# Moving two low-part subtractions of the output weights behind the last attention scans, and one up-projection ahead of a transpose

## The chip, the cores and the metric

The kernel runs on the 8 cores of one Trainium2 chip. Each core computes 256 of the 2048 tokens by itself; the cores exchange nothing. The metric is the time of the slowest core on the device, in microseconds (us). The median before the change is 568.03 us.

## The reference

One layer of a decoder trunk on x of 2048 tokens by 1024 channels, all in float32:

```
h = RMSNorm(x);  proj = h @ w_in
y_a = chunked spatial gating (4 heads),  y_b = stick-breaking attention (8 heads),  y_c = causal pooling mixer
y = per-head RMSNorm(concat(y_a, y_b, y_c))        # 16 heads of 64
x = x + y @ w_o
h = RMSNorm(x);  z = h @ w_up  ->  causal depthwise conv of width 3  ->  silu(g) * u  ->  @ w_down
x = x + that;  final RMSNorm
```

The change lies at the joint of three stages: the end of the attention, the product `y @ w_o`, and the start of `h @ w_up`.

## The kernel before

Every engine has a hand-written program. Engines wait for each other by semaphores, and each engine works strictly in the order in which its program is written, so the code's order sets everything.

**Split products.** A float32 product is made of three fast ones. A matrix is split in a high part (a rounded copy, by ScalarE) and a low part (matrix minus high part, by VectorE or GpSimd); `split_products` (lines 219 to 221) multiplies high by high, low by high and high by low. So each weight block of 128x1024 goes through four hands: SyncE loads it (`wo_raw`, `up_raw`), ScalarE makes the high part (`high_o`, `high_up`), VectorE or GpSimd the low part (`low_o`, `low_up`), TensorE multiplies.

**The weights of the output product.** `w_o` has eight such blocks, dc = 0 to 7. There are two raw buffers, `wo_raw[dc % 2]`. SyncE loads blocks 0 and 1 early and then waits before block dc until the low part of block dc-2 is made (`wo_ready(sp, dc - 2)`), since the low part is the last reader of the raw buffer. ScalarE's `high_o(dc)` waits for the transfer of block dc.

**The end of the attention.** Attention runs in units; the last key tile, T = 0, has nine: `step` 0 to 8 counts them (one for the halo, eight single heads), and steps 9 to 12 are the tail of the pipeline. For a unit n, TensorE makes scores (`scores`), ScalarE two sigmoids (`gates`), VectorE two scans (`scan`, lines 1434 and 1436), GpSimd the weighing (`weigh`, line 862), two steps later TensorE turns it (`turn`, line 1920), ScalarE and VectorE split it (`high_att`, `low_att`, line 1453), and four steps later TensorE multiplies with v (`multiply_v`, line 1939) and VectorE adds the result (`add_y`, line 1480). `multiply_v` for one head waits for `add_y` of the head before, as both use the bank `y_acc`.

**Between attention and output product.** VectorE spreads the inverse root means of the heads (`spread_heads`, lines 1603 and 1604), TensorE transposes them (`turn_heads`, line 2084), VectorE multiplies (`norm_y`, line 1609), ScalarE and VectorE split y (`high_y`, line 1199, and `low_y`, line 1614). The attention heads reach `y_t` through `join_heads` (TensorE, line 2049) and `copy_b` (ScalarE, line 1170). `sum_heads` (TensorE, line 2062) sums the squares that `square_y` (ScalarE, lines 1184 and 1185) makes. `output(dc, ats)` is TensorE's share of `y @ w_o`; it begins with `output(0, range(0, 2))`, then `sum_heads(3)`. On ScalarE the order at this place is

```
square_y(2), high_o(2), high_o(3), copy_b(2), high_y(0), high_y(1), copy_b(3), square_y(3), high_y(2), ...
```

so `high_y(0)`, on which the first matmul of `y @ w_o` waits, stands behind the transfers of the blocks 2 and 3.

**The second norm.** TensorE's order is `up(0)`, `sum_last` (sum of squares over the partitions, line 2177), `up(1)`, then four small transposes (line 2228) that wait for `spread2_done`, then `up(2)` and on. `up(i)` is the up-projection of one block of 128 columns, 24 matmuls of 128x260. The factor that these transposes spread is made by VectorE (mean, lines 1738 and 1739), GpSimd (power, lines 996 and 997), VectorE (copies, lines 1741 and 1742); behind the transposes ScalarE copies the result to `rstd2` (line 1274), and every later step of the convolution (`scale_z`, `last_tap`, `taps`) needs it. The weights of `up(i)` for i of 5 and more come from ScalarE's `high_up(i)`, which stands between the convolution's operations, and from GpSimd's `low_up(i)` (line 986).

Of the kernel before, what the change touches and what calls it, by code (L numbers as in the profile page):

```python
# [40 lines left out]
NF = DFF // P  # L41
# [63 lines left out]
def v_job(J):  # L105
    T, part = NT - 1 - J // 4, J % 4
    return (T, part - 2, 2 * (J // 4) + part - 2) if part >= 2 else None
# [25 lines left out]
def job_before(n):  # L133

    for J, half in half_jobs(n - 1):
        if half:
            return J
    return None
# [22 lines left out]
def x_step(n):  # L161

    T, s = step_in_tile(n)
    return (T - 2, s) if T is not None and T >= 2 else (None, None)
# [217 lines left out]
def build(nc, io):  # L382
    m = memory(nc)
    with ExitStack() as ctx:
# [620 lines left out]
        def _(act):  # L1005
# [181 lines left out]
            def high_o(dc):  # L1187
                act.wait_ge(wo_loaded[dc % 2], 16 * (dc // 2 + 1))
                if dc == 2:

                    act.wait_ge(sgu_done, 2)
                if dc >= WORING:
                    act.wait_ge(wo_done, dc - WORING + 1)
                act.activation(wo_hi[dc % WORING][:], m["wo_raw"][:, dc % 2].rearrange("p (k d) -> p k d", k=KD), ACT.Copy).then_inc(wo_high, 1)
# [6 lines left out]
            for n in range(NU + AV_LAG):  # L1201
                J = job_before(n)
                if J is not None and v_job(J):
                    high_v(J)
                if n < NU:
                    gates(n)
                X, s = x_step(n)
                if n == 1:
                    keep_rms(NT - 2)
                if J is not None and k_job(J):  # L1210
                    high_k(J)
                step = last_step(n)
                if step in (9, 10):
                    copy_b(step - 9)
                if TURN_LAG <= n < NU + TURN_LAG:
                    high_att(n - TURN_LAG)
                for Y, q in x_quarters(n):
                    high_x(Y, q)
                for b in range(BPT):
                    if X is not None and s == square_step(X, b):  # L1220
                        square_tokens(X, b)
                for Y in range(NT - 2):
                    if n == turn_step(Y):
                        keep_rms(Y)
                if step == 5:
                    scale_c()
                if step == 6:
                    act.wait_ge(yc_done, 2)
                    square_y(0)
                if step == 7:  # L1230
                    act.wait_ge(ya_done, 2)
                    square_y(1)
                if step in (6, 7):
                    high_o(step - 6)
                if step == 10:
                    act.wait_ge(yb_copied, 2)
                    square_y(2)
                if step in (11, 12):
                    high_o(step - 9)
# [106 lines left out]
        def _(dve):  # L1346
# [251 lines left out]
            def spread_heads(g):  # L1598
                cols, w = group_cols(g), 2 * len(GROUPS[g])
                dve.wait_ge(head_pow, g + 1)  # L1600
                if g:
                    dve.wait_ge(head_bc, GROUPS[g].start)
                dve.tensor_copy(m["head_spread"][:, 0:NBLK, 0:w], m["y_stat"][:, 1, 0:NBLK, cols].unsqueeze(3).to_broadcast([P, NBLK, w, HD])).then_inc(head_spread_done, 1)
                dve.tensor_copy(m["head_spread"][0:NHALO, NBLK, 0:w], m["y_stat"][0:NHALO, 1, NBLK, cols].unsqueeze(2).to_broadcast([NHALO, w, HD])).then_inc(head_spread_done, 1)
# [22 lines left out]
            def low_o(dc):  # L1627
                dve.wait_ge(wo_high, dc + 1)
                dve.tensor_tensor(wo_lo[dc % WORING][:], m["wo_raw"][:, dc % 2].rearrange("p (k d) -> p k d", k=KD),
                                  wo_hi[dc % WORING][:].bitcast(F32), ALU.subtract).then_inc(wo_split, 1)  # L1630

            for n in range(NU + AV_LAG):
                if n == AV_LAG:

                    dve.wait_ge(pooled_done, 2)
                T, s = step_in_tile(n)
                X, _ = x_step(n)
                sums = sums_of(n - AV_LAG) if n >= AV_LAG else []
                J = job_before(n)
                if J is not None:  # L1640
                    if k_job(J):
                        scale_k(J)
                    else:
                        low_v(J)
                if sums:
                    add_y(sums[0])
                if n < NU:
                    scan(n)
                    if weighed_in_bank(n):
                        weigh(n)  # L1650
                    if n == LAST[T] and T:
                        mark_queries(T - 1)
                if TURN_LAG <= n < NU + TURN_LAG:
                    low_att(n - TURN_LAG)
                if len(sums) > 1:
                    add_y(sums[1])
                folded = n - AV_LAG - 1
                if 0 <= folded < NU and UNITS[folded][0] == HALF and UNITS[folded][1]:
                    fold_y(UNITS[folded][1])
                if n == 0:  # L1660
                    square_means_v()
                if n == 6:
                    norm_v()
                if n == 7:
                    gain_v()
                if X is not None and s == mean_step(X):
                    mean_tokens(X)
                if X is not None and s == mean_step(X) + 1:
                    spread_rms(X)
                step = last_step(n)  # L1670
                if step == 6:
                    gate_a(0)
                    gate_a(1)
                if step in (7, 8):
                    head_means(step - 7)
                if step in (7, 9):
                    low_o((step - 7) // 2)
                if step == 11:
                    spread_heads(0)
                if step == 12:  # L1680
                    head_means(2)
            dve.wait_ge(gains_loaded, 64)
# [131 lines left out]
        def _(pe):  # L1814
# [290 lines left out]
            for n in range(NU + AV_LAG):  # L2105
# [29 lines left out]
                step = last_step(n)  # L2135
# [87 lines left out]
            up(0)  # L2223
            sum_last(x2_squared, x2_summed, 64, len(BLOCK_ROWS))
            up(1)
            pe.wait_ge(spread2_done, 2)
            for b, w in enumerate(BLOCK_ROWS):
                mm = pe.transpose(own_block(y_acc[:, 0:TOK], b), m["x2_spread"][:, b] if b < NBLK else m["x2_spread_halo"][:, b - NBLK], ident[0:w, 0:w])
            mm.then_inc(bc2_done, 1)
            for i in range(2, 2 * NF):  # L2230
                up(i)
                if i == 4:
                    pe.wait_ge(x2_done, KD)
                    pe.wait_ge(rstd2_done, 1)
                    turn_residual(0, 0)
                    pe.wait_ge(mean2_done, 3)
                    turn_residual(0, 1)
# [96 lines left out]
```

## Time and profile before

| | before |
|---|---|
| median of 3 runs | 568.03 us (567.87 to 585.3) |
| profiled execution, device time | 565.57 us |
| its slowest core, first to last instruction | core 5, 563.8 us |
| the other cores | 559.4 to 563.1 us |
| TensorE busy (matmuls) | 547.9 us (97%) |
| VectorE busy | 393.2 us (70%) |
| ScalarE busy | 315.8 us (56%) |
| GpSimd busy | 286.3 us (51%) |

The profile is of one execution; times in it are in us from the start of a core's span. Engines are PE (TensorE), DVE (VectorE), ACT (ScalarE), POOL (GpSimd) and SP (SyncE, which issues the transfers here). A row of a timeline has the start, the duration, the engine, the line of code, the operation, output and inputs, and in brackets the idle time ahead of it and who ended that. Names are without their numbers. "PEclk" is TensorE's granted clock, where 1.00 is 2.4 GHz and 0.50 is 1.2 GHz.

### The profile page before, as it was taken

The numbers are of one execution on the slowest core, as the hardware profiler recorded it, in microseconds if no ns is written. First come the engines' busy times: TensorE is split into PE (matmuls) and PEld (weight loads), VectorE is DVE, ScalarE is ACT, GpSimd is POOL, SyncE is SP. The second block draws the span as 40 slices with busy tenths as digits, with TensorE's granted clock in tenths as the row PEclk, the third lists the DMA queues.
The fourth block names the chain that finished last, engine by engine and source line by source line (L and its number), as shares of the span: only waits on it lengthen the run. The fifth ranks groups of instructions, "written<-read, shape, count | busy, mean of one in ns | idle before, by whom it ended". The sixth has DMA issues, their size and how long they took to land.

```text
span 563.8 us, 10593 instructions; the slowest of 8 cores (559.4 to 563.8 us)
## 1 busy us (share of the span) xinstructions
PE 547.9 (97%) x3858; PEld 510.1 (90%) x3858; DVE 393.2 (70%) x668; ACT 315.8 (56%) x599; POOL 286.3 (51%) x306
## 2 busy tenths in 40 slices
PE   7999999999999999999999999989999999999995
PEld 7898999999989899998998979989999999988884
DVE  2979969796666788677568976875667776765502
ACT  5777585354545565565455754656666677545402
POOL 4642578351514356483644454757887898600000
PEclk9999999999999999999999979989999999999999
DMA  8986855443342515134043133845665766136601
GB/s 221 327 269 175 202 140 140 118 116 109 89 136 76 149 40 149 38 76 114 1 113 121 44 101 128 283 150 187 221 216 162 231 189 197 58 106 230 223 2 75
DMA packets 35459, 80.68 MB, mean 143 GB/s; under 512 B 6480, under 2 KB 15056, under 8 KB 35280
## 3 DMA queue, kind: packets, MB, share of 16 engines
q1 hardware_dynamic: 35264, 79.74, 47.6%
q8 instruction: 31, 0.51, 0.4%
q10 hardware_dynamic: 144, 0.26, 0.1%
q14 instruction: 20, 0.16, 0.1%
HBM read 68.97 MB, written 1.05 MB: 124 GB/s over the span
## 4 chain that ended last, share of the span: by engine, by line
PE 81%; DVE 6%; issue 5%; ACT 3%; POOL 2%; DMA 2%; SPq 1%; POOLq 0%; DVEq 0%; ACTq 0%
PE proj L219 12%; PE proj L221 12%; PE proj L220 12%; PE turned L219 5%; PE turned L221 5%; PE turned L220 5%; PE z L219 4%; PE z L221 4%; PE z L220 4%; PE z L1899 3%; PE turned L1920 3%; PE y_acc L1939 2%; DMA w_raw<-in_w_first 2%; PE y_acc L1936 1%; DVE wq_lo L1358 1%
## 5 line engine op out<-in xcount | busy, mean ns | idle before, releaser
L219 PE MATMUL proj<-x_hi,wk_hi 128*128 128x256 f32 x256 | 74.4, 291 | 0.8 <-DVE wk_lo L1358 0.8
L986 POOL TENSOR_TENSOR up_lo<-up_raw,up_hi 128x1024 fp32r<-128x1024 f32 x28 | 67.2, 2406 | 15.1 <-ACT up_hi L1258 14.9
L220 PE MATMUL proj<-x_lo,wk_hi 128*128 128x256 f32 x256 | 72.4, 283 | 0.0
L221 PE MATMUL proj<-x_hi,wk_lo 128*128 128x256 f32 x256 | 72.3, 283 | 0.0
L856 POOL COPY carry<-keep 128x2 f32<-128x2 f32 (+1 forms) x56 | 10.5, 187 | 95.3 <-DVE keep L1434 52.5
L219 PE MATMUL proj<-wv_hi,x_hi 128*128 128x512 f32 x128 | 52.3, 408 | 0.0
L219 PEld LDWEIGHTS proj<-x_hi,wk_hi 128*128 128x128 f32 x256 | 48.8, 191 | 1.4 <-DVE wk_lo L1358 1.1
L221 PE MATMUL proj<-wv_hi,x_lo 128*128 128x512 f32 x128 | 50.1, 391 | 0.0
L220 PE MATMUL proj<-wv_lo,x_hi 128*128 128x512 f32 x128 | 50.0, 391 | 0.0
L220 PEld LDWEIGHTS proj<-x_lo,wk_hi 128*128 128x128 f32 x256 | 48.9, 191 | 0.0
L221 PEld LDWEIGHTS proj<-x_hi,wk_lo 128*128 128x128 f32 x256 | 48.8, 191 | 0.0
L812 POOL TENSOR_TENSOR x_lo<-x_raw,x_hi 128x512 fp32r<-128x512 f32 x30 | 38.8, 1296 | 19.4 <-ACT x_hi L1036 19.4
L1453 DVE TENSOR_TENSOR att<-turned,att 128x512 fp32r<-128x512 f32 x48 | 32.3, 673 | 13.2 <-ACT att L1108 13.2
L862 POOL TENSOR_TENSOR gate<-keep,gate 128x512 f32<-128x512 f32 (+1 forms) x36 | 41.0, 1140 | 0.0
L1097 ACT ACTIVATE gate<-z 128x512 f32<-128x512 f32 (+1 forms) x36 | 20.6, 571 | 36.1 <-PE z L1899 33.8
L986 POOL TENSOR_TENSOR up_lo<-up_raw_more,up_hi 128x1024 fp32r<-128x1024 f32 x13 | 33.3, 2564 | 8.0 <-ACT up_hi L1258 8.0
L219 PE MATMUL z<-x_hi,up_hi 128*128 128x260 f32 x128 | 36.4, 284 | 0.0
L220 PE MATMUL z<-x_lo,up_hi 128*128 128x260 f32 x128 | 36.1, 282 | 0.0
L221 PE MATMUL z<-x_hi,up_lo 128*128 128x260 f32 x128 | 36.1, 282 | 0.0
L1002 POOL TENSOR_TENSOR x_stat<-x_stat,minus_half 128x1 f32<-128x1 f32 x2 | 1.1, 558 | 68.0 <-DVE x_stat L1784 68.0
L1480 DVE TENSOR_TENSOR y_sb<-y_sb,y_acc 128x260 f32<-128x260 f32 x56 | 23.3, 416 | 16.4 <-PE y_acc L1939 13.7
L838 POOL TENSOR_TENSOR k_lo<-k_raw,k_hi 128x512 fp32r<-128x512 f32 x16 | 21.8, 1363 | 22.1 <-ACT k_hi L1064 22.0
(377 smaller groups left out, 1906.0 us busy)
## 6 DMA issues: line engine op xcount, KB each, us to landing
up_raw<-in_w_up SPq DMA_DIRECT2D x30, 512.0 KB, 3.9
wd_raw<-in_w_down SPq DMA_DIRECT2D x22, 512.0 KB, 4.5
x_raw<-in_x_tiles SPq DMA_DIRECT2D x28, 256.0 KB, 3.0
x_tok<-in_x_tokens SPq DMA_DIRECT2D x14, 512.0 KB, 3.9
up_raw_more<-in_w_up SPq DMA_DIRECT2D x14, 512.0 KB, 3.8
w_raw<-in_w_first SPq DMA_DIRECT2D x11, 512.0 KB, 9.6
k_t<-k_hi SPq DMA_DIRECT2D x32, 128.0 KB, 2.4
k_t<-k_lo SPq DMA_DIRECT2D x32, 128.0 KB, 2.4
```

The costliest lines, as they stand in the source:

```text
L219: pe.matmul(out, sh, mh, start=first and i == 0, stop=False)
L220: pe.matmul(out, sh, ml, start=False, stop=False)
L221: mm = pe.matmul(out, sl, mh, start=False, stop=last and i == n - 1)
L812: pool.tensor_tensor(x_low(X)[:, ks, 0:w], x_raw(X, q), x_high(X)[:, ks, 0:w].bitcast(F32), ALU.subtract).then_inc(xlo_done, 1)
L838: pool.tensor_tensor(low[:], k_raw(e)[:], high[:].bitcast(F32), ALU.subtract).then_inc(k_split, 1)
L862: pool.tensor_tensor(g, m["keep"][0:r, n % RING, 0:w, 1:TW + 1], g, ALU.mult).then_inc(weighted, 1)
L986: pool.tensor_tensor(m["up_lo"][:, i % 4], up_raw(i).rearrange("p (k f) -> p k f", k=KD), m["up_hi"][:, i % 4].bitcast(F32), ALU.subtract) ...
L1097: act.activation(m["gate"][0:r, n % RING, 0:w], zz, ACT.Sigmoid).then_inc(gate_done, 1)
L1453: dve.tensor_tensor(att_columns(r, 1, own), turned[r % 2][:].rearrange("p (c t) -> p c t", t=P), att_columns(r, 0, own).bitcast(F32), ALU. ...
L1480: dve.tensor_tensor(y_h, y_h, y_acc[:, 0:TOK], ALU.add).then_inc(y_added, 1)
L1899: mm = pe.matmul(out, m["q_t"][:, h, a, own], k_t[T % 2][:, h], start=a == 0, stop=a == 1)
L1920: mm = pe.transpose(bank[:, (2 * c + x) * P:(2 * c + x + 1) * P], gate[:, x, keys], ident[:])
```

## The change

Three things move; nothing is added or removed. On ScalarE, `high_o(0)` and `high_o(1)` go from the steps 6 and 7 to the steps 8 and 9. On VectorE, `low_o(0)` goes from step 7 to step 10, and `low_o(1)` from step 9 to step 11, behind `spread_heads(0)`. On TensorE, `up(2)` goes ahead of the four transposes of the second norm.

```
@@ scalar
-                if step in (6, 7):
-                    high_o(step - 6)
+                if step in (8, 9):
+                    high_o(step - 8)
@@ vector
-                if step in (7, 9):
-                    low_o((step - 7) // 2)
+                if step == 10:
+                    low_o(0)
                 if step == 11:
                     spread_heads(0)
+                    low_o(1)
@@ tensor
             up(1)
+            up(2)
             pe.wait_ge(spread2_done, 2)
             for b, w in enumerate(BLOCK_ROWS):
                 mm = pe.transpose(...)
             mm.then_inc(bc2_done, 1)
-            for i in range(2, 2 * NF):
+            for i in range(3, 2 * NF):
                 up(i)
```

On VectorE at step 7, ahead of the last scan (`keep` is what the scan writes, `wo_lo0` the low part of block 0), the order changes as follows.

```order
 L1595 TENSOR_SCALAR y_stat<-misc 128x2x4 [waits stat_ready,head_sums]
 L1596 TENSOR_SCALAR y_stat<-misc 4x4
-L1629 TENSOR_TENSOR wo_lo0<-wo_raw,wo_hi0 128x1024 [waits wo_high]
 L1480 TENSOR_TENSOR y_sb<-y_sb,y_acc 128x260 [waits y_added,av_done]
 L1436 SCALAR_TENSOR_TENSOR keep<-z1,keep,here 128x256 [waits weighted,carry_in,keep_done]
```

The last scan no longer has the low part of block 0 ahead of it. On VectorE at the steps 9 to 12, behind the last scan (line 1480 adds an attention product, line 1453 is a low part of the attention, line 1603 the spread of the heads' factors), the order changes as follows.

```order
 L1480 TENSOR_TENSOR y_sb<-y_sb,y_acc 128x260 [waits y_added,av_done]
 L1453 TENSOR_TENSOR att<-turned0,att 128x4x128 [waits att_high]
-L1629 TENSOR_TENSOR wo_lo1<-wo_raw,wo_hi1 128x1024 [waits wo_high]
-L1480 TENSOR_TENSOR y_sb<-y_sb,y_acc 128x260 [waits y_added,av_done]
-L1453 TENSOR_TENSOR att<-turned1,att 128x4x128 [waits att_high]
+L1480 TENSOR_TENSOR y_sb<-y_sb,y_acc 128x260 [waits y_added,av_done]
+L1453 TENSOR_TENSOR att<-turned1,att 128x4x128 [waits att_high]
+L1629 TENSOR_TENSOR wo_lo0<-wo_raw,wo_hi0 128x1024 [waits wo_high]
 L1480 TENSOR_TENSOR y_sb<-y_sb,y_acc 128x260 [waits y_added,av_done]
 L1603 COPY head_spread<-y_stat 128x512 [waits head_pow]
 L1604 COPY head_spread<-y_stat 4x256
+L1629 TENSOR_TENSOR wo_lo1<-wo_raw,wo_hi1 128x1024 [waits wo_high]
```

Both low parts now stand behind all but the last two additions of the attention. On TensorE at the second norm, before the change (`z1` is the bank of `up(1)`, `turned0` that of `up(2)`), the rows are these.

```order
L220 MATMUL z1<-x2_lo,up_hi 128x260
L221 MATMUL z1<-x2_hi,up_lo 128x260
L2228 MATMUL y_acc<-ident,x2_spread 128x128 [waits spread2_done]
L2228 MATMUL y_acc<-ident,x2_spread 128x128
L2228 MATMUL y_acc<-ident,x2_spread_halo 128x2 x2
L219 MATMUL turned0<-x2_hi,up_hi 128x260 [waits x2_done,wu_split_dve]
```

At the same place with the change, from the last matmuls of `up(2)` to the first of `up(3)` (bank `turned1`), they are these.

```order
L220 MATMUL turned0<-x2_lo,up_hi 128x260
L221 MATMUL turned0<-x2_hi,up_lo 128x260
L2230 MATMUL y_acc<-ident,x2_spread 128x128 [waits spread2_done]
L2230 MATMUL y_acc<-ident,x2_spread 128x128
L2230 MATMUL y_acc<-ident,x2_spread_halo 128x2 x2
L219 MATMUL turned1<-x2_hi,up_hi 128x260 [waits x2_done,wu_split_pool]
```

The 24 matmuls of `up(2)` now stand ahead of the wait for `spread2_done`, and all that hangs on the transposes stands behind them.

## Rows read from the trace of the kernel before

**Rows 1.** The page: TensorE's granted clock in 40 equal slices, in tenths.
```profile
PEclk9999999999999999999999979989999999999999
```

**Rows 2.** Spans and mean granted clock of three of the eight cores.
```profile
core 5: 563.8 us, clock 0.988
core 6: 561.9 us, clock 0.991
core 7: 561.4 us, clock 0.997
```

**Rows 3.** The chain that ended last, 316 to 337 us: start, us, what.
```profile
320.62 1.66 DVE wo_lo L1629
...
325.72 1.13 DVE wo_lo L1629
```

**Rows 4.** Timeline of TensorE, core 5, 326 to 338 us.
```profile
327.33 0.72 PE L1939 MATMUL y_acc<-att,v_t 128*128 128x260 f32 x4 [0.92 <-DVE y_sb L1480]
...
331.76 3.83 PE L2049 MATMUL proj<-y_sb,comb 128*128 128x260 f32 x8
...
337.38 1.28 PE L2062 MATMUL misc<-head_sel,y_sq 128*128 128x2 f32 x12
```

**Rows 5.** Timeline of VectorE, core 5, 327 to 333 us.
```profile
327.19 0.69 DVE L1453 TENSOR_TENSOR att<-turned,att 128x512 fp32r<-128x512 f32 x1
...
328.43 0.42 DVE L1603 COPY head_spread<-y_stat 128x512 f32<-128x512 f32 x1
...
332.75 1.21 DVE L1629 TENSOR_TENSOR wo_lo<-wo_raw,wo_hi 128x1024 fp32r<-128x1024 f32 x1
```

**Rows 6.** Timeline of ScalarE, core 5, 327 to 337 us.
```profile
327.15 0.62 ACT L1185 ACTIVATE y_sq<-y_t 128x512 f32<-128x512 f32 x1
...
330.23 1.06 ACT L1194 ACTIVATE wo_hi<-wo_raw 128x1024 fp32r<-128x1024 f32 x1 [1.51 <-DMA wo_raw<-in_w_o]
333.90 0.39 ACT L1170 ACTIVATE y_t<-proj 128x260 f32<-128x260 f32 x1 [2.62 <-PE proj L2049]
334.18 0.90 ACT L1199 ACTIVATE y_hi<-y_t,g_mix 128x260 fp32r<-128x260 f32 x2
```

**Rows 7.** SyncE's queue, core 5, 325 to 330 us: the load of block 3.
```profile
326.88 0.33 SPq L750 DMA_DIRECT2D wo_raw<-in_w_o  x1
```

**Rows 8.** Timeline of TensorE, core 1, 330 to 336 us.
```profile
330.50 2.02 PE L2049 MATMUL proj<-y_sb,comb 128*128 128x260 f32 x8
332.35 1.05 PE L2084 MATMUL turned<-ident,head_spread 128*128 128x128 f32 x6
334.15 1.32 PE L2062 MATMUL misc<-head_sel,y_sq 128*128 128x2 f32 x12
```

**Rows 9.** SyncE's queue and ScalarE, core 1: issue of block 3, and its high part.
```profile
326.66 0.33 SPq L750 DMA_DIRECT2D wo_raw<-in_w_o  x1
...
330.85 1.06 ACT L1194 ACTIVATE wo_hi<-wo_raw 128x1024 fp32r<-128x1024 f32 x1 [2.34 <-DMA wo_raw<-in_w_o]
```

**Rows 10.** Stretches of core 5: us, busy PE, PEld, DVE, ACT, POOL; PEclk, DMA, GB/s.
```profile
330.00:332.00 2.00, 2.00 (x9) 1.30 (x9) 1.12 (x5) 1.06 (x1) 0.93 (x1) 0.50 0.00 0
...
366.00:384.00 18.00, 16.54 (x129) 16.05 (x129) 12.09 (x22) 10.24 (x17) 10.92 (x6) 0.91 0.45 134
```

**Rows 11.** The same of core 6, near the start and at the second norm.
```profile
6.00:8.00 2.00, 0.31 (x3) 0.07 (x1) 0.00 (x0) 0.77 (x2) 0.76 (x1) 1.00 0.94 293
...
10.00:12.00 2.00, 2.00 (x11) 2.00 (x11) 0.27 (x2) 1.40 (x3) 1.43 (x1) 0.50 1.01 324
...
366.00:384.00 18.00, 16.52 (x142) 16.05 (x142) 12.57 (x24) 10.69 (x18) 10.93 (x6) 1.00 0.50 155
```

**Rows 12.** Timelines of TensorE, core 5, at the spread of the second norm.
```profile
370.22 0.28 PE L221 MATMUL z<-x_hi,up_lo 128*128 128x260 f32 x1
371.96 0.44 PE L2228 MATMUL y_acc<-ident,x_spread 128*128 128x128 f32 x2 [1.46 <-DVE x_spread_halo L1742]
```

**Rows 13.** Timeline of GpSimd, core 5: the low part of the ninth up-block.
```profile
385.51 2.39 POOL L986 TENSOR_TENSOR up_lo<-up_raw,up_hi 128x1024 fp32r<-128x1024 f32 x1 [1.79 <-ACT up_hi L1258]
```

## The prediction, made before the changed kernel ran

> **What bounds the kernel now.** I read the busy table first: TensorE is busy 97% of the span, and the waits of TensorE from 308 us to the end add up to three, all of them near the two places of the change. From 376 us on TensorE waits for nothing. So a time gained or lost ahead of that point reaches the end in full, and the only question is what TensorE does between 320 and 376 us. The granted clock comes next: it is full but for the slices around 330 and 373 us [rows 1]. Core 5, the slowest, has 563.8 us, core 6 has 561.9 and core 7 has 561.4 [rows 2].
>
> At the end of the attention the chain of waits runs through the two low parts that are moved [rows 3]. They delay an addition of VectorE for which TensorE idles 0.92 us [rows 4], and 0.22 us at the addition before. Then the clock falls to half on core 5 [rows 10], and the eight matmuls of the joining take 3.83 us there [rows 4] against 2.02 us on core 1 [rows 8], which kept its full clock. Cores 0, 3, 4 and 5 fell here, cores 1, 2, 6 and 7 did not. At the second norm TensorE stands still between the last matmul of `up(1)` and the transposes [rows 12].
>
> The sum is made against the profiled execution (span 563.8 us of core 5, device time 565.57 us). The median of the runs, 568.03 us, is 2.5 us above that; I add the difference of the spans to the median.
>
> **Term 1, the low parts leave the scans: gain 0.** Without `low_o(0)` the last scan starts about 1.5 us earlier. But TensorE is at work until 325 us anyway with its own list, so only its idle time of 0.22 and 0.92 us can go. That is then lost again. The head sums behind the next product wait for `square_y(2)`, whose second part started at 327.15 us and took 0.62 [rows 6]; it follows an attention copy that comes only 0.25 us earlier. And `low_o(0)` now lies ahead of the addition for head 7. VectorE ends the last attention low part at about 327.6 (0.69 us from 326.95, [rows 5]), `low_o(0)` at 328.8 (1.21, [rows 5]), the addition at 329.2 (0.42). TensorE's last attention product then starts at about 329.2, where it started at 329.16. The bounds are -0.3 and +0.2 us; I take 0.
>
> **Term 2, what is queued behind `low_o(0)` and `low_o(1)`: +0.2 us at half clock, +3.2 us at full clock.** Their end frees the raw buffers for the transfers of the blocks 2 and 3. Block 3's was issued at 326.88 [rows 7] and ScalarE, which idled for it, went on at 330.23 [rows 6]: 3.35 us. On core 1 the same pair is 326.66 and 330.85: 4.19 us [rows 9]. These are the two bounds of the landing; I take 3.35, that of the core the sum is made on. With the change:
> - `low_o(0)` ends at 328.8; block 2 lands at 332.15. `high_o(2)` ran at 327.7 before.
> - spread_heads(0) (two copies, 0.34 us until the second starts and 0.28 for it) ends at about 329.8, `low_o(1)` at 330.95; block 3 lands at 334.3. `high_o(3)` starts there instead of 330.23, so 4.1 us later, and ends at 335.3.
> - `copy_b(2)`, `high_y(0)`, `high_y(1)` are next in ScalarE's order: 335.3, 335.6, to 336.5 (0.3 from start to start, then 0.90 for two, [rows 6]). Before, `high_y` started at 334.18 because `copy_b(2)` waited 2.62 us for the slow joining [rows 6]. So the slack there was 2.6 us, and 4.1 us are asked of it.
> - `low_y(0)` ends at 336.5, which is just where TensorE began `output(0)` before (337.38 less its six matmuls, 0.8 us, [rows 4]). `copy_b(3)` and the squares end at 337.6, and `sum_heads(3)` starts there, against 337.38 [rows 4]: +0.2 us.
> - On a core with full clock TensorE had reached `sum_heads(3)` at 334.15 [rows 8], which is 334.4 in core 5's time (its first product of this stretch started 0.22 earlier, too). The transfers are no faster there, so it now waits to 337.6 as well: +3.2 us. It ends `turn_heads(1)` at about 333.6 (332.35 + 1.05 + 0.2, [rows 8]) and stands idle till 336.5, about 2.9 us.
>
> With the slow landing all this is 0.8 us more. Behind this point I see nothing late: blocks 4 and 5 come 0.8 us later than before, but the transposes of group 2 (342.3) need only `spread_heads(2)`, which moves from 340.9 to about 341.7.
>
> **Term 3, the clock behind that new pause: +1.5 us, bounds 0 and +3.0.** Core 6 had such a pause at its start: busy 0.31 us of two, and the clock was at half from then to beyond 12 us [rows 11]. The smaller pause at the second norm took the clock on two of eight cores. It costs 13 matmuls of 0.12 us within the same 18 us (142 on core 6 against 129 on core 5, [rows 10, 11]), so 1.5 us. The fall at 329 us cost 3.0 us (337.38 against 334.4 in one clock). The upper bound is that, the lower bound no fall. I take the middle row, as dense matmuls follow here as at the second norm.
>
> The Trainium skill has a rule that speaks against the change here: "TensorE: Matmul & The Clock Gate", Part 1, says that TensorE's full clock is only lent to it while it is active and is taken back once it has idled. By it term 3 is paid; by the row at the second norm, where six of eight cores kept the clock, it would mostly not be, and the span would be 563.5 us, the second case below.
>
> **Term 4, `up(2)` ahead of the transposes: -1.6 us, and -1.5 us more where the clock fell.** Its matmuls run from 370.34 (0.12 behind the last one, [rows 12]) to 373.2. The transposes, which started at 371.96, start at 373.2 without a wait, and 1.62 us of standing still are gone. With no pause there, the fall of the clock on cores 2 and 5 should go too (1.5 us, above). The price is that `rstd2` comes 1.25 us later. Its users are the convolution and, through ScalarE's order, the weights of later blocks. TensorE comes 3.2 us earlier on core 5. The tightest is block 8: its low part started at 385.51 and took 2.39 us [rows 13]; ScalarE's part now comes about 0.8 us later, so it is ready at 388.7, and TensorE wants it at 389.2. Slack 0.5 us, so 0; if the cover is gone it costs under 1 us once, and later blocks have more slack, since GpSimd needs 2.4 us a block and TensorE 2.9.
>
> **The sum by cores.** Core 5: 563.8 + 0.2 + 1.5 - 1.6 - 1.5 = 562.4 (less where it falls early again). Core 6: 561.9 + 3.2 + 1.5 - 1.6 = 565.0. Core 7: 561.4 + 3.1 = 564.5. The slowest is 565.0 us, 1.2 us above 563.8. So 568.0 + 1.2 = **569.2 us**. The gain at the norm is real, and is more than eaten by what the late transfers cost the cores that had run well.
>
> **The rivals.**
> - *The clock holds behind the new pause (term 3 is 0).* Speaks for it: the norm's pause of 1.6 us cost six of eight cores nothing. Against: this one is nearly twice as long, with thin work ahead of it. Core 6 then has 563.5 us: 567.7.
> - *The transfers stay hidden and the gain is whole (faster).* The place is `high_o(3)`: if the blocks land by 330.8 in all (2 us after `low_o(0)`), or the clock on the slow cores falls early as before, so that the joining hides them. Term 2 and 3 are then about 0 on the slowest core, the gain is 1.6 to 3.1: spans of 561.5, so 565.7. Against: no landing in these rows is under 3.3 us.
> - *Long fall and slow landing.* Both upper bounds: 3.0 instead of 1.5 and 0.8 on top: 565.0 + 2.3 = 567.3, so 571.5.
> - *The moved weights of `up` come late.* Under 1 us at block 8, so 570 at most; it is inside the forecast's range.
>
> **How the numbers follow.** The forecast (568.2 to 570.2) gets 0.50, the holding clock 0.18, the whole gain 0.15, the long fall 0.12, anything larger 0.05. The range of 566.0 to 571.4 leaves out about half of the third and fourth case and the rest. The forecast's own range is 568.2 to 570.2. A measurement of this kernel tells about 2% (11 us) from no change; no case comes near it, so faster and slower get 0.01 each, within 2% gets 0.98.
>
> **What would show it.** Right: ScalarE's `high_o(3)` at about 334 us with a wait of over 3 us for the transfer, and no wait of TensorE on an addition near 327; a wait of TensorE at `output(0)` of 2 to 3 us on cores at full clock; `sum_heads(3)` near 337.6; at the norm no wait at all and full clock from there on. Wrong: `high_o(3)` before 332, TensorE waiting at block 8, 9 or 10 of the up-projection, or a pause left at the norm.

## The result, and the profile after

| | before | after |
|---|---|---|
| median, runs of both kernels side by side | 567.87 us | 572.41 us |
| lowest of five | 566.92 us | 568.41 us |
| ratio to the kernel before, 95% interval | | 1.0057 (1.003 to 1.0083) |
| profiled execution, device time | 565.57 us | 568.41 us |
| slowest core of it | core 5, 563.8 us | core 7, 566.7 us |

The change costs 0.6%, that is 3.2 us by the ratio; the forecast was 1.2 us. That is under 2%, but the interval does not reach 1. Some executions run with the clock of one half of the chip held lower (at 0.81) for some 160 us; ratios leave them out, and where too few others remained for an experiment, only its profiled execution is given.

The page of after (its first line, TensorE's busy time with share and count, and the granted clock in 40 slices in tenths) answers to [rows 1].

```profile
span 566.7 us, 10593 instructions; the slowest of 8 cores (563.4 to 566.7 us)
...
PE 549.5 (97%) x3858; PEld 511.8 (90%) x3858; DVE 390.5 (69%) x668; ACT 315.6 (56%) x599; POOL 285.8 (50%) x306
...
PEclk8999999999999999999999977999999999999998
```

The dip near 330 us is as deep as before and twice as long (slices 24 and 25 show 7 and 7), and the dip at 373 us is gone. The spans of the three cores answer to [rows 2].

```profile
core 5: 566.1 us, clock 0.986
core 6: 565.4 us, clock 0.990
core 7: 566.7 us, clock 0.982
```

The timeline of TensorE on core 7, 328 to 340 us, answers to [rows 4] and [rows 8].

```profile
328.20 0.71 PE L1940 MATMUL y_acc<-att,v_t 128*128 128x260 f32 x4 [0.17 <-DVE y_sb L1480]
329.45 1.39 PE L2063 MATMUL misc<-head_sel,y_sq 128*128 128x2 f32 x12 [0.54 <-ACT y_sq L1185]
331.12 1.20 PE L1940 MATMUL y_acc<-att,v_t 128*128 128x260 f32 x4 [0.28 <-DVE y_sb L1480]
...
333.69 3.83 PE L2050 MATMUL proj<-y_sb,comb 128*128 128x260 f32 x8
...
339.35 0.36 PE L219 MATMUL z<-y_hi,wo_hi 128*128 128x260 f32 x1 [0.82 <-DVE y_lo L1614]
```

The wait of 0.92 us is gone. Three small ones are there: 0.17 us where 0.22 us stood before, and two new ones of 0.54 and 0.28 us. The joining runs at half clock (3.83 us), and then the first matmul of the output product waits. The timelines of VectorE and ScalarE on core 7 say for what (rows of [rows 5] and [rows 6]).

```profile
329.43 1.22 DVE L1629 TENSOR_TENSOR wo_lo<-wo_raw,wo_hi 128x1024 fp32r<-128x1024 f32 x1
330.56 0.42 DVE L1480 TENSOR_TENSOR y_sb<-y_sb,y_acc 128x260 f32<-128x260 f32 x1
...
331.43 1.21 DVE L1629 TENSOR_TENSOR wo_lo<-wo_raw,wo_hi 128x1024 fp32r<-128x1024 f32 x1
```
```profile
334.04 1.06 ACT L1194 ACTIVATE wo_hi<-wo_raw 128x1024 fp32r<-128x1024 f32 x1 [4.64 <-DMA wo_raw<-in_w_o]
336.95 1.06 ACT L1194 ACTIVATE wo_hi<-wo_raw 128x1024 fp32r<-128x1024 f32 x1 [1.85 <-DMA wo_raw<-in_w_o]
...
338.18 0.91 ACT L1199 ACTIVATE y_hi<-y_t,g_mix 128x260 fp32r<-128x260 f32 x2
```

ScalarE stands still for 4.64 and 1.85 us until blocks 2 and 3 have landed, and `high_y`, for which TensorE waits, is behind them. The chain that ended last (start, us, what) gives block 3's transfer from its release to its landing:

```profile
331.50 1.14 DVE wo_lo L1629
332.66 4.26 DMA wo_raw<-in_w_o
336.95 0.64 ACT wo_hi L1194
```

Core 6 kept the full clock through the joining. Its timeline of TensorE shows the whole pause:

```profile
333.17 1.06 PE L2085 MATMUL turned<-ident,head_spread 128*128 128x128 f32 x6
337.60 0.56 PE L219 MATMUL z<-y_hi,wo_hi 128*128 128x260 f32 x1 [3.38 <-DVE y_lo L1614]
```

Three stretches of core 7 (us, then busy PE, PEld, DVE, ACT and POOL, PEclk, DMA share, GB/s) answer to [rows 10] and [rows 11].

```profile
338.00:340.00 2.00, 1.18 (x9) 0.95 (x9) 1.28 (x4) 1.97 (x7) 0.00 (x0) 1.00 0.41 162
...
344.00:346.00 2.00, 2.00 (x11) 2.00 (x10) 0.03 (x1) 0.00 (x0) 1.95 (x1) 0.50 0.78 221
...
366.00:384.00 18.00, 18.00 (x153) 17.57 (x153) 11.21 (x16) 9.39 (x17) 10.71 (x8) 1.00 0.55 184
```

Behind the pause the dense product starts at full clock and is at half (0.50) in the second stretch. In the third, at the norm, TensorE is now busy for all 18 us: 153 matmuls against 129 and 142.

To set cores and kernels side by side I take three moments of TensorE, counted from the first gate product (the one out of `sgu_w` and `v_pad`), which the change doesn't touch: the third head sums (`sum_heads(3)`, numbered from 0 as in the code), the first sum of the second norm (output of `ones` and the sums of x), and the end. All numbers of the experiments below are read in this way.

| profiled execution, eight cores | third head sums | norm's sum (mean) | from there to the end |
|---|---|---|---|
| before | 21.3 to 24.4 | 50.2 to 54.5 (51.6) | 196.2, on two cores 197.7 |
| after | 24.8 to 25.6 | 55.3 to 57.2 (56.1) | 194.5 |
| `e10`: the change again | 24.4 to 26.5 | 54.9 to 59.5 (57.0) | 194.5, on three cores 196.1 |
| `e1`: only `up(2)` moved | 21.3 to 24.5 | 50.2 to 54.5 (51.5) | 194.5 |
| `e2`: only the `w_o` parts moved | 24.3 to 26.9 | 53.1 to 58.9 (56.4) | 196.2 to 196.5, on two cores 197.7 |
| `e3`: change, four raw buffers | 21.7 to 24.7 | 50.6 to 56.0 (52.2) | 194.5 to 194.7 |

Up to the norm's sum the change loses 4.5 us in the mean: 2.6 us ahead of the third head sums and 1.8 us between them and the norm's sum.

### The profile page after: what moved, and what is told of

The parts are those of the page before. It is cut to its first block, busy times and chain, and to the rows that moved or that the text cites. A ratio compares the mean times of both kernels' runs of the same rounds, so it can differ in the third digit from the quotient of the medians.

```text
span 566.7 us, 10593 instructions; the slowest of 8 cores (563.4 to 566.7 us)
## 1 busy us (share of the span) xinstructions
PE 549.5 (97%) x3858; PEld 511.8 (90%) x3858; DVE 390.5 (69%) x668; ACT 315.6 (56%) x599; POOL 285.8 (50%) x306
## 4 chain that ended last, share of the span: by engine, by line
PE 80%; DVE 7%; issue 5%; ACT 3%; DMA 2%; POOL 2%; SPq 1%; POOLq 0%; DVEq 0%; ACTq 0%
PE proj L219 12%; PE proj L221 11%; PE proj L220 11%; PE turned L219 5%; PE turned L221 5%; PE turned L220 5%; PE z L219 4%; PE z L221 4%; PE z L220 4%; PE z L1900 3%; PE turned L1921 3%; PE y_acc L1940 2%; DMA w_raw<-in_w_first 2%; PE y_acc L1937 1%; DVE wq_lo L1358 1%
## 5 line engine op out<-in xcount | busy, mean ns | idle before, releaser
L219 PE MATMUL proj<-wv_hi,x_hi 128*128 128x512 f32 x128 | 52.2, 408 | 0.0
```

What stands on the lines that cost most here:

```text
L219: pe.matmul(out, sh, mh, start=first and i == 0, stop=False)
```

## The experiments

**e1: only the third up-projection.** The parts of `w_o` stay where they were.

```
@@ tensor of before
             up(1)
+            up(2)
             pe.wait_ge(spread2_done, 2)
...
-            for i in range(2, 2 * NF):
+            for i in range(3, 2 * NF):
```

> Only the third up-projection is moved ahead of the four transposes; the parts of w_o stay as before. Theory (the loss is made by the late w_o transfers, the norm is a gain): no wait of TensorE at the transposes, 1.6 us gained on every core and up to 3.1 us on one whose clock fell there, so 564.9 to 566.4 against 568.0 before. Rival (the later rstd2 holds the convolution and the up-weights back and is what costs): TensorE waits for up-weights near block 8, and the time is 569 or more.

The ratio to before is 0.994 (0.9902 to 0.9978): 0.6% less time, with an interval that does not reach 1. The transposes of the norm no longer wait; on core 1 TensorE has

```profile
371.81 0.28 PE L221 MATMUL turned<-x_hi,up_lo 128*128 128x260 f32 x1
371.93 0.38 PE L2229 MATMUL y_acc<-ident,x_spread 128*128 128x128 f32 x2
```

where [rows 12] had a wait of 1.46 us. The way from the norm's sum to the end is 194.5 us on all eight cores. The attention's end is unchanged: ScalarE waits 1.65 us for block 3 and then for the joining, not for the weights.

```profile
331.89 1.06 ACT L1194 ACTIVATE wo_hi<-wo_raw 128x1024 fp32r<-128x1024 f32 x1 [1.65 <-DMA wo_raw<-in_w_o]
...
333.42 0.39 ACT L1170 ACTIVATE y_t<-proj 128x260 f32<-128x260 f32 x1 [0.47 <-PE proj L2049]
```

**e2: only the parts of w_o.** The change without the move of `up(2)`.

```
@@ tensor of after
             up(1)
-            up(2)
             pe.wait_ge(spread2_done, 2)
...
-            for i in range(3, 2 * NF):
+            for i in range(2, 2 * NF):
```

> Only the high and low parts of the w_o blocks 0 and 1 are moved; the up-projection stays behind the transposes. Theory: everything that the changed kernel lost and the 1.6 us or more that the norm gives it, so 573 to 575.5; TensorE's wait at the transposes is back at about 1.5 us. Rival (the move at the norm is what costs): 568 or less.

Its profiled execution took 572.37 us (no ratio), with spans of 564.4 to 570.6 us, just under the 573 to 575.5 us expected; up to the norm's sum it is 4.8 us above before in the mean. The slowest is core 0, which kept its clock through the joining and then has the longest pause of all:

```profile
339.47 0.56 PE L219 MATMUL z<-y_hi,wo_hi 128*128 128x260 f32 x1 [5.01 <-DVE y_lo L1614]
```
```profile
333.16 1.06 ACT L1194 ACTIVATE wo_hi<-wo_raw 128x1024 fp32r<-128x1024 f32 x1 [4.87 <-DMA wo_raw<-in_w_o]
337.08 1.06 ACT L1194 ACTIVATE wo_hi<-wo_raw 128x1024 fp32r<-128x1024 f32 x1 [2.86 <-DMA wo_raw<-in_w_o]
```

So the loss is that of the `w_o` parts alone. The two halves of the change hardly touch each other (the exception is the wait under Term 4 below).

**e3: the change with four raw buffers.** Blocks 2 and 3 are loaded into two more buffers (`y_out`, unused at that time) long before, so that their transfers wait for no low part.

```
@@ after
+        def o_raw(dc):
+            return m["wo_raw"][:, dc % 4] if dc % 4 < 2 else m["y_out"][:, dc % 4 - 2]
...
-                if dc >= 2:
-                    wo_ready(sp, dc - 2)
-                sp.dma_start(m["wo_raw"][:, dc % 2], io["w_o"][dc]).then_inc(wo_loaded[dc % 2], 16)
+                if dc >= 4:
+                    wo_ready(sp, dc - 4)
+                sp.dma_start(o_raw(dc), io["w_o"][dc]).then_inc(wo_loaded[dc % 4], 16)
```

> The changed kernel with four raw buffers for w_o instead of two (the other two lie in the memory of the output rows, unused until the end), so that the loads of blocks 2 and 3 wait for no low part; the order of ScalarE, VectorE and TensorE is that of the changed kernel. Theory: ScalarE no longer waits 4.6 and 1.9 us for these transfers, TensorE's wait at the first w_o matmul goes, head sums 3 stand 3 to 4 us earlier on cores with full clock, and the second fall of the clock (near 341 us) goes: 564.5 to 567.5. Rival (the moved ScalarE and VectorE work itself, or the clock fall near 330 us, makes the loss): 570 or more.

The ratio is 0.9955 (0.9901 to 1.0008): not to be told from before, but the interval lies below that of the change (1.003 to 1.0083). On core 1 the high parts follow each other without a wait, ScalarE waits for the joining again, and TensorE's pause is 0.42 us:

```profile
328.34 2.00 ACT L1197 ACTIVATE wo_hi<-y_out 128x1024 fp32r<-128x1024 f32 x2
332.90 0.39 ACT L1173 ACTIVATE y_t<-proj 128x260 f32<-128x260 f32 x1 [2.56 <-PE proj L2053]
```
```profile
335.05 0.36 PE L219 MATMUL z<-y_hi,wo_hi 128*128 128x260 f32 x1 [0.42 <-DVE y_lo L1617]
```

The order of all engines is that of the change, and only the transfers are early: 3.9 of the 4.5 us up to the norm's sum are back. The transfers are the cause of the loss. Of what is left, 0.6 us in the mean, the larger part is one core in which the half clock of 331 us lasted until 345, without any wait of TensorE ahead of the output product.

**e6: the kernel before with up(2) moved and four raw buffers.** It asks whether early transfers are worth something without the move of the low parts. Its edit is that of `e1` and that of `e3` together:

```
@@ before
+            up(2)                      # behind up(1)
-                sp.dma_start(m["wo_raw"][:, dc % 2], io["w_o"][dc]).then_inc(wo_loaded[dc % 2], 16)
+                sp.dma_start(o_raw(dc), io["w_o"][dc]).then_inc(wo_loaded[dc % 4], 16)
```

> The kernel before with the third up-projection moved and with four raw buffers for w_o; nothing of w_o is moved. Theory: ScalarE's wait of 1.5 to 2.6 us for block 3 goes, but TensorE did not hang on it, so the same as with the up-projection alone, 564 to 566.5; the pause of 0.9 us for an addition stays and the clock falls near 330 us on some cores. Rival (that wait was on the path, too): 562 to 564 and head sums 3 earlier than 21.3 us after the gate products on cores at full clock.

The ratio is 0.9942 (0.9916 to 0.9967), as `e1`. On three of the six cores of its profiled execution whose clock was not held down the third head sums are at +21.3 and the norm's sum at +50.2, as in `e1`, and on the three that lost the clock at +24.3 to +24.4 and +53.2 to +53.3. In the old order the transfers were hidden already.

**e4: the split of y ahead of the waiting weights.** ScalarE's `high_o(2)` and `high_o(3)` go behind `high_y(0)`, `high_y(1)` and `square_y(3)`, and VectorE's `low_o(2)` behind `low_y(0)`, `low_y(1)`.

```
@@ scalar of after, behind the attention
-                if step in (11, 12):
-                    high_o(step - 9)
             copy_b(2), high_y(0), high_y(1)
+            high_o(2)
             copy_b(3), square_y(3)
+            high_o(3)
@@ vector of after
-            low_o(2)
             low_y(0), low_y(1)
+            low_o(2)
```

> The changed kernel with two raw buffers, but on ScalarE copy_b(2), high_y(0) and high_y(1) stand ahead of high_o(2), and copy_b(3) and square_y(3) ahead of high_o(3); on VectorE low_y(0) and low_y(1) stand ahead of low_o(2). The transfers land as late as in the changed kernel. Theory (it is the queue behind the transfers on ScalarE that costs): the first w_o matmul no longer waits 0.8 us or more, 566 to 569. Rival (the lateness of the blocks 2 and 3 themselves costs): TensorE waits instead at output(2), and the time is 571 or more.

Its profiled execution took 569.16 us (no ratio), with the norm's sum at 54.0 to 56.6 (mean 55.2): 0.9 us better than the change, no more, and just over the 566 to 569 us expected. TensorE waits later instead, though not for a weight as the rival had it. The wait ahead of the output product is gone, but block 4, which is loaded into the buffer of block 2, is late instead. On core 3 ScalarE waits for it, VectorE makes block 4's low part behind that, and the spread of the third pair of heads, for which TensorE waits, is behind the low part:

```profile
341.44 1.06 ACT L1194 ACTIVATE wo_hi<-wo_raw 128x1024 fp32r<-128x1024 f32 x1 [2.21 <-DMA wo_raw<-in_w_o]
```
```profile
342.53 1.23 DVE L1629 TENSOR_TENSOR wo_lo<-wo_raw,wo_hi 128x1024 fp32r<-128x1024 f32 x1 [1.93 <-ACT wo_hi L1194]
343.67 0.42 DVE L1603 COPY head_spread<-y_stat 128x512 f32<-128x512 f32 x1
```
```profile
344.34 0.59 PE L2085 MATMUL y_acc<-ident,head_spread 128*128 128x128 f32 x3 [1.63 <-DVE head_spread L1604]
```

With two buffers a lateness of the first low parts is handed on from block to block; another order on ScalarE only chooses who pays. That later wait, of 1.19 to 1.67 us on five cores, has matmuls back to back ahead of it, and only two of the five (cores 3 and 5) had a new fall of the clock behind it.

**e5: only the second low part behind the scans.** `low_o(0)` stays at step 7, `low_o(1)` goes to step 11 as in the change; `high_o(0)` at step 6, `high_o(1)` at step 9.

```
@@ scalar of after
-                if step in (8, 9):
-                    high_o(step - 8)
+                if step in (6, 9):
+                    high_o((step - 6) // 3)
@@ vector of after
-                if step == 10:
+                if step == 7:
                     low_o(0)
```

> The changed kernel with high_o(0) and low_o(0) back at steps 6 and 7; only the pair of block 1 stays moved (high_o(1) at step 9, low_o(1) behind spread_heads(0)). Theory (each low part holds back one transfer, and the last transfer decides): block 2 lands early, but block 3's transfer is issued about 0.4 to 1 us earlier than in the changed kernel at best, so high_o(3) still waits for it over 3 us; TensorE still waits at the first w_o matmul on cores at full clock, somewhat shorter, and head sums 3 come 24 us or more after the gate products; 567 to 571. Rival (block 0's pair alone makes the loss): as with the up-projection alone, 564 to 566.

The ratio is 1.0011 (0.9977 to 1.0046), which is not to be told from before, nor clearly from the change. The norm's sum is at 52.5 to 57.4 (mean 54.8). Block 3 alone is late now. The wait for it on core 0 is 4.94 us, where the change had 4.64 and 1.85 for the two, and TensorE waits behind it:

```profile
335.55 1.06 ACT L1194 ACTIVATE wo_hi<-wo_raw 128x1024 fp32r<-128x1024 f32 x1 [4.94 <-DMA wo_raw<-in_w_o]
```
```profile
337.95 0.56 PE L219 MATMUL z<-y_hi,wo_hi 128*128 128x260 f32 x1 [2.43 <-DVE y_lo L1614]
```

The third head sums come at 23.4 to 24.5, 1 us earlier than with both moved. Of the 4.5 us up to the norm's sum 3.2 are still lost in the mean (54.8 against 51.6): `low_o(1)`, the last to free a buffer, carries the larger part.

**e8: the second low part last, with the transfers early.** `e6` with `low_o(1)` one step behind that of the change, to get at the 0.92 us of [rows 4] for itself.

```
@@ vector of e6
-                if step in (7, 9):
-                    low_o((step - 7) // 2)
+                if step == 7:
+                    low_o(0)
...
                 if step == 12:
                     head_means(2)
+                    low_o(1)
```

> The third up-projection moved, four raw buffers for w_o, block 0's parts as before the change, and low_o(1) alone moved on VectorE, behind head_means(2) at step 12 (high_o(1) stays at step 7). Theory: TensorE's wait of 0.9 us for an addition goes, no transfer hangs on low_o(1), and head sums 3 stand at 21.3 us after the gate products or a little less on cores at full clock; if the pause is what takes the clock near 330 us, fewer cores fall there than four of eight: 563 to 566. Rival (removing that pause gives nothing, since low_o(1) then delays norm_y): head sums 3 at 21.7 us or later, 565.5 to 568.

The ratio is 0.9952 (0.9924 to 0.9981), no better than `e1` or `e6`. The wait of 0.92 us became 0.17 (and one of 0.52 us for `square_y(2)` came behind it), but the third head sums of core 1, the one readable core that kept its clock, came at +22.25, 0.9 us later than in `e1` and `e6`. The low part's 1.20 us on VectorE now lies ahead of `norm_y`, the second spread and `low_y`, and TensorE waits there:

```profile
336.06 0.36 PE L219 MATMUL z<-y_hi,wo_hi 128*128 128x260 f32 x1 [0.51 <-DVE y_lo L1617]
```

So the pause of 0.92 us has no gain behind it even with all transfers early.

**e7 and e9: work for TensorE in the pause.** The change with 12, then 32, matmuls of 128x256 ahead of the output product, whose result nobody reads.

```
@@ tensor of after, ahead of output(0, range(0, 2))
+            wo_ready(pe, 0)
+            pe.wait_ge(rbc_done, NT)
+            for _ in range(12):        # e9: 32
+                pe.matmul(misc[:, 256:512], wo_hi[0][:, 0], wo_hi[0][:, 2:4].rearrange("p k d -> p (k d)"), start=True, stop=True)
```

> The changed kernel with 12 further matmuls of 128x256 (fast ones, into a part of the bank misc that nothing reads any more) on TensorE ahead of the first w_o matmul, where it waits. They take 1.4 us at full and 2.8 us at half clock. Theory (the pause is what makes the clock fall again near 341 us): no or fewer cores at half clock between 337 and 349 us, against eight of eight; up to 0.6 us later at the head sums 3. Rival (the clock falls there for another reason, such as the thin work behind the first matmuls): all cores fall again.

The 12 took up to 1.7 us, but they ran at the pause's start, and on six cores 1.75 to 2.5 us of it were left, so the expectation of few or no falls missed. The device time of its one execution was 567.7 us, and the norm's sum came at 54.5 to 57.0 (mean 56.4). All six had a new fall to half clock behind it (five of them had kept the full clock up to there); the two cores that waited for nothing had no new one. Core 2 of `e7`, TensorE and then the stretch behind:

```profile
334.38 1.69 PE L2154 MATMUL misc<-wo_hi 128*128 128x256 f32 x12
338.09 0.36 PE L219 MATMUL z<-y_hi,wo_hi 128*128 128x260 f32 x1 [2.02 <-DVE y_lo L1614]
```
```profile
340.00:342.00 2.00, 2.00 (x11) 1.95 (x12) 2.00 (x6) 0.61 (x1) 0.84 (x1) 0.50 0.41 104
```

> The change with 32 matmuls of 128x256 (instead of 12), whose result nobody reads, ahead of the first matmuls of the output product, so that TensorE has work for the whole of the pause there. With the 12 the pause shrank but stayed at 1.75 to 2.5 us on six cores, and these six had the clock at half again behind it; the two cores without a pause did not. Theory (standing still there takes the clock): 32 of them are about 3.7 us, so no core waits more than 0.3 us at the output product, and no core has a new fall between 338 and 349 us; from the third head sums to the end of the second norm's product it is 28.9 to 30.1 us on every core, as before the change; cores that kept the clock at 329 us reach the norm at +54 to +54.5 us from the start of the gate products, against +56.6 to +57.0 with 12; cores that fell there at +56 to +57, since the filler itself makes them about 2 us late. Rival (the fall comes from the small float32 products ahead, whatever stands between): a new fall on six or more cores again, and +58 us and more on all of them.

With 32 no core waits at the output product, and none of the four cores that can be read there has a new fall behind it. The other four say nothing on it: their clock was held at 0.81 from 342 us on, which is where a fall would have come. Core 1 of `e9`:

```profile
334.13 4.09 PE L2154 MATMUL misc<-wo_hi 128*128 128x256 f32 x32
338.06 0.29 PE L219 MATMUL z<-y_hi,wo_hi 128*128 128x260 f32 x1
```
```profile
342.00:344.00 2.00, 2.00 (x18) 1.84 (x16) 0.17 (x1) 0.00 (x0) 2.00 (x1) 1.00 0.81 274
```

It starts the product 4 us late and is at the norm's sum at +53.95, where the three cores of after and `e10` that kept the clock up to the real pause needed 57.2 to 58.5. From the third head sums to the norm's sum the four readable cores took 28.9 to 29.6 us, as before the change. The expectation missed on cores 0 and 7, where the early fall (the one near 330 us, ahead of the joining) lasted for 10.2 us: the filler runs at half clock there and makes them 4 us late, not 2, so they reach the norm at +58.7 to +59.1. As a remedy it is worthless, as a test it says, on four cores, that the second fall is the pause's.

**e10: the change once more.**

> The change itself, unaltered, for a second profile and more runs. It asks two things. Whether the fall of the clock near 331 us on all eight cores belongs to the change or was partly chance: if it belongs to it, seven or eight cores show it again; if the short waits ahead of it only make it a matter of chance as before the change, four or five of eight do. And whether the new fall behind the wait at the output product is there on all cores: the theory wants it on each core that waits 0.6 us or more there. The third head sums at +24.5 to +25.7 us from the start of the gate products on all cores by either, and a ratio of 1.003 to 1.008 to the kernel before.

Two executions gave 571.76 and 572.51 us, against 565.75 to 568.66 for before in the same row (too few for an interval). The profiled one, 572.51 us, has spans of 562.8 to 570.8 us: this is the usual case of the change, and the profile above its best. Core 1 shows all of the loss, the pause, and further on a new small one:

```profile
338.93 0.36 PE L219 MATMUL z<-y_hi,wo_hi 128*128 128x260 f32 x1 [3.66 <-DVE y_lo L1614]
...
372.48 0.39 PE L219 MATMUL z<-x_hi,up_hi 128*128 128x260 f32 x1 [0.78 <-DVE x_lo L1722]
```
```profile
374.00:376.00 2.00, 2.00 (x13) 1.97 (x10) 0.63 (x3) 1.98 (x3) 1.07 (x2) 0.52 0.12 14
```

The early fall near 331 us was on six of eight cores here (in after it was on seven; core 6 fell in the pause), which is between the two answers that the expectation allowed. Three cores lost the clock at the norm as well.

**Nine profiles, core by core.** The pause ahead of the output product, and whether the clock fell anew in it or within the next microseconds (before, after, `e1`, `e2`, `e3`, `e5`, `e7`, `e9`, `e10`: 68 cores, without the four of `e9` that can't be read there):

| pause | cores | with a new fall |
|---|---|---|
| 0.6 us and more | 31 | 31 |
| 0.42 to 0.50 us | 6 | 2 |
| 0.14 us and less | 31 | 1 |

The one in the last row is core 0 of `e10`, which has the longest pause of that row. In `e6` and `e8` twelve more cores can be read: one has a pause of 0.51 us and eleven have none, and no new fall came on any. "No new fall" is not the same as full clock: on core 0 of `e3`, cores 1 and 2 of `e4` and core 5 of `e8` the early fall lasted for 13.7 us, well into the product, without a pause.

## Why the prediction was right or wrong

The direction was right, and so was the mechanism in its main steps; the loss was sized too small. 3.2 us by the ratio are against 1.2, and the median of 572.41 us lies 1.0 us above the range's upper end (567.87 us by 1.0057 is 571.1, inside it). What came is the third rival, "long fall and slow landing", with its 571.5 us, to which I gave 0.12.

**Term 1 (0, bounds -0.3 and +0.2): right as far as it went.** The wait of 0.92 us is gone and returns as 0.54 us for `square_y(2)` and 0.28 us for the addition behind `low_o(0)`, the two places named. The head sums before those (`sum_heads(2)`) come 0.5 us earlier on all cores, and the last product gives part of it back. `e8` shows the same from the other side.

**Term 2 (+0.2 at half clock, +3.2 at full): the mechanism right, the size 0.6 us short.** `high_o(3)` behind a wait for the transfer, `high_y` behind it, TensorE waiting at `output(0)`: each is there, and `e3` takes the loss away by taking away the late transfers alone. The third head sums were expected at +24.6 on every core (337.6 us less core 5's 313.04) and came at 24.8 to 25.6, in `e10` at 24.4 to 26.5. The step that failed is "I take 3.35": block 3 needed 4.26 us on core 7, and 3.9 to 4.5 us (mean 4.2) on the eight cores, from issue to `high_o(3)`. The 3.35 us were next to the fastest of the eight in before, which took 3.3 to 4.4 us (mean 3.9), so most of the miss is the choice of the row; [rows 9] had a slower one. The rest may come from the overlap: on core 7 block 2 is loaded from 330.67 and block 3 from 332.66 us, while each had the DMA engines for itself before, and in `e5`, where block 2 has long landed, it took 3.3 to 3.8 us. That is argued, not tested. In `e2`, on core 0, ScalarE waited 2.86 us for it instead of 1.85.

**Term 3 (+1.5, bounds 0 and +3.0): it came at its upper bound, on more cores than forecast.** On core 7, the slowest, the way from the third head sums to the norm's sum went from 28.9 to 32.0 us, +3.1, with 6.8 us at half clock; on cores 5 and 6 it is +2.9 and +2.6. On cores 0 to 4 the way is 30.2 to 30.5 us, with 3.4 us at half, where seven of eight cores of before took 28.7 to 29.3: there the forecast's 1.5 fits. I had priced the fall by the case at the norm (13 matmuls), which is the short one, though the fall at 329 us had shown the long one. And I had expected it behind pauses of about 3 us only: core 7 waited 0.82 us. The rule of the Trainium skill ("TensorE: Matmul & The Clock Gate", Part 1), that the full clock is lent to an active TensorE and taken back from an idle one, was weighed against the norm's row, where six of eight cores kept the clock; here the trace agrees with the rule, on 31 of 31 cores that waited 0.6 us or more. Behind the longer waits at the norm of before (1.46 us) and in `e4` (1.19 to 1.67 us) it does so on two of eight and two of five.

**Term 4 (-1.6, and -1.5 where the clock fell): right in the profile of after, and not quite in `e10`.** The way from the norm's sum to the end is 194.5 against 196.2 and 197.7: -1.7 and -3.2. No up-block is late. But the promise that no fall is left at the norm held only for cores that come on time. In the ten profiles with `up(2)` moved 72 cores can be read at this place, and 11 of them wait 0.5 us or more for the low part of x just ahead of the norm's sum, nearly all of them late ones; 7 of these 11 lose the clock there, 1.6 us each, and none of the other 61.

**The sum by cores.** Core 7 was expected at 564.5 us and took 566.7. Its parts: 561.4, +3.7 (Term 2, forecast +3.2), +3.1 (Term 3, forecast +1.5), -1.7 (Term 4, forecast -1.6), +0.2 for a later start of the stretch. In `e10` core 5, the slowest with 570.8: 563.8, +2.1, +4.3, -1.7, +2.2. The forecast had core 5 lose 0.2 us up to the head sums and gain 3.1 us at the norm, and so named core 6 the slowest; the transfers were late even for a core with a slow joining. It also left the early fall on the cores that had it before; in after seven of eight had it, core 7 among them, and core 7 was still 3.7 us late at the head sums, since these now hung on the transfers. The new pause and its fall hit whichever core, so the slowest of eight gets the worst of them: in such a case I would now price the slowest core near the upper bound and not at the middle.

**The sign.** The rival of the whole gain needed the blocks by 330.8 us; they landed at 334.0 and 337.0.

## What to carry to other kernels

An instruction that is the last reader of a double buffer is also the release of a transfer: before moving it later, follow the transfer to the in-order queue that waits for it and to what stands behind it there. Judge the two halves of such an edit apart: here `up(2)` ahead of the transposes gives the whole gain by itself (ratio 0.994; `e6` and `e8`, which contain it, are no better), and the `w_o` parts cost 4.5 us up to the norm. If a short stall of TensorE is replaced by a later one ahead of dense work, add a fall of the clock at its longest observed price, once per pause, for the slowest core. This is a rule of caution from one kernel.

## What was new about the hardware

- A pause of 0.6 to 0.9 us ahead of dense matmuls was enough for a stretch at half clock (1.2 GHz): 3.4 us on most cores, 6.8 us on others, costing about 1.5 and 3 us. The 1.46 us at the norm had cost six of eight cores nothing in the kernel before. What differs in the traces is what TensorE did ahead of it: matmuls back to back at the norm, and here the small products and short waits of the attention's tail. That this is the cause is argued, not shown. The wait in `e4` behind matmuls back to back speaks for it (1.19 to 1.67 us, two of five cores); the waits of 0.5 to 0.8 us at the norm's sum, which have such matmuls ahead and small products behind, speak against a rule so simple (seven of eleven).
- The fall near 331 us, ahead of the joining, differs from core to core and from run to run: it came on 4 of 8 cores in before and in `e1`, on 3 to 8 of 8 in the seven profiles that have the change's order at this place (42 of 56 cores), against 12 of 24 in before, `e1` and `e5`. Whether the three short waits make it more frequent stays open. The Trainium skill ("TensorE: Matmul & The Clock Gate", Part 1) says that the number of slow matmuls differs from run to run of the same kernel. By core 1 in the two profiles of the change, with a fall at 329.5 us in one and none before its pause in the other, the trace agrees.
- From its issue to its use by ScalarE a load of 512 KB that was alone (block 3) took 3.3 to 4.4 us on the eight cores of before. In `e5`, with block 2 long landed, it took 3.3 to 3.8 us. With block 2's load still under way it took 3.9 to 4.5 us in after. What makes the landing vary between cores was not tried.
